# Decode attention of a hybrid step: three of four page groups with keys loaded in turned form, page numbers read ahead

### What does this kernel compute?

```python
def mla_sample(x, cache_ckv, cache_kpe, page_table, w_down, g_q, w_uq, g_kv, w_uk, w_uv, w_o):
    ...
    past_ckv = cache_ckv[page_table].reshape(B, -1, MLA_KV_LORA).astype(c_kv.dtype)
    past_kpe = cache_kpe[page_table].reshape(B, -1, MLA_ROPE).astype(k_pe.dtype)
    ...
    q_lat = jnp.einsum('bthd,rhd->bthr', q_nope, w_uk)
    s = (jnp.einsum('bthr,bkr->bhtk', q_lat, all_ckv)
         + jnp.einsum('bthd,bkd->bhtk', q_pe, all_kpe)).astype(jnp.float32) * MLA_SCALE
    s = jnp.where(key_idx[None, :] <= q_idx[:, None], s, -jnp.inf)
    p = jax.nn.softmax(s, axis=-1).astype(all_ckv.dtype)
    o_lat = jnp.einsum('bhtk,bkr->bthr', p, all_ckv)
    ...
```

### Which lines change?

Group 3 joins the groups whose keys are loaded in turned form, so TensorE, VectorE and ScalarE turn only group 0. Page numbers of pairs 1 and 2 are read between the page loads of pair 0, those of the odd pages that only the key loads need between and behind the page loads of pair 1, and those of pair 3 behind the page loads of pair 2. The key loads are put in another order: the keys of group 3 of pair 0 stand behind the page loads of groups 0 and 1 of pair 1, those of pair 1 behind the page loads of pair 2, and those of pairs 2 and 3 behind the page loads of pair 3.

```diff
--- before.py
+++ after.py
@@ -53,7 +53,7 @@
 GROUPS = PAGES // 4
 CACHES = 4
 C_TS = 6
-LAID = (1, 2)
+LAID = (1, 2, 3)
 KEYS = 4 * PAGE
 
 GH, DK, DV = 4, 128, 256
@@ -509,15 +509,15 @@
         def page_id(eng, b, pg):
             return eng.value_load(table[0:1, PAGES * b + pg:PAGES * b + pg + 1], min_val=0, max_val=N_POOL - 1)
 
-        def odd_pages(eng, bp):
+        def odd_pages(eng, bp, groups=range(GROUPS)):
 
             return {(x, i): page_id(eng, batch_of(x)[0], 4 * batch_of(x)[1] + i)
-                    for x in range(2 * GROUPS * bp, 2 * GROUPS * (bp + 1)) if laid(x) for i in (1, 3)}
-
-        def load_keys(eng, bp, even, odd):
+                    for x in range(2 * GROUPS * bp, 2 * GROUPS * (bp + 1)) if laid(x) and batch_of(x)[1] in groups for i in (1, 3)}
+
+        def load_keys(eng, bp, even, odd, groups):
 
             for x in range(2 * GROUPS * bp, 2 * GROUPS * (bp + 1)):
-                if laid(x):
+                if laid(x) and batch_of(x)[1] in groups:
                     if x >= C_TS:
                         eng.wait_ge(s_score, 2 * (x // 2 - 2))
                     g = batch_of(x)[1]
@@ -538,14 +538,23 @@
                 held = range((b * PAGES + 4 * g) * page_w // W4, ((b * PAGES + 4 * g + 4) * page_w - 1) // W4 + 1)
                 return max(x % HEADS if x < 2 * HEADS else HEADS - 1 for x in held)
 
-            page = None
+            def half_ids(bp, group):
+
+                return [[page_id(eng, b, odd + 2 * i) for i in (2 * group, 2 * group + 1)] for b in (2 * bp, 2 * bp + 1)]
+
+            def ids(bp):
+
+                return [[x for part in of[bp] for x in part[e]] for e in range(2)]
+
+            of = {bp: [] for bp in range(PAIRS)}
+            of[0] = [half_ids(0, g) for g in range(GROUPS)]
+            odds = [{} for _ in range(PAIRS)]
+            if not odd:
+                odds[0] = odd_pages(eng, 0)
+                load_keys(eng, 0, ids(0), odds[0], (1, 2))
             for bp in range(PAIRS):
-                last = page
-                page = [[page_id(eng, b, odd + 2 * i) for i in range(PAGES // 2)] for b in (2 * bp, 2 * bp + 1)]
-                if not odd and bp == 0:
-                    load_keys(eng, 0, page, odd_pages(eng, 0))
-                if not odd and bp >= CACHES // 2:
-                    load_keys(eng, bp - 1, last, odd_pages(eng, bp - 1))
+                if not odd and bp == CACHES // 2:
+                    load_keys(eng, 1, ids(1), odds[1], (1, 2))
                 for g in range(GROUPS):
                     if 2 * bp >= CACHES:
 
@@ -559,9 +568,24 @@
                             eng.wait_ge(s_out, 32)
                         for i in range(2):
                             eng.dma_start(cache[b % CACHES][:, 4 * g + odd + 2 * i, :],
-                                          io["cache"][page[b % 2][2 * g + i]]).then_inc(landed[bp % (CACHES // 2)][g], 16)
+                                          io["cache"][of[bp][g][b % 2][i]]).then_inc(landed[bp % (CACHES // 2)][g], 16)
+                    if bp == 0:
+                        for later in (1, 2):
+                            of[later].append(half_ids(later, g))
+                    if bp == 1 and not odd:
+                        odds[1] |= odd_pages(eng, 1, (g,))
+                        if g == 1:
+                            load_keys(eng, 0, ids(0), odds[0], (3,))
+                if bp == 2:
+                    if not odd:
+                        load_keys(eng, 1, ids(1), odds[1], (3,))
+                        odds[2] = odd_pages(eng, 2)
+                        load_keys(eng, 2, ids(2), odds[2], (1, 2))
+                        odds[3] = odd_pages(eng, 3)
+                    of[3] = [half_ids(3, g) for g in range(GROUPS)]
             if not odd:
-                load_keys(eng, PAIRS - 1, page, odd_pages(eng, PAIRS - 1))
+                load_keys(eng, 2, ids(2), odds[2], (3,))
+                load_keys(eng, 3, ids(3), odds[3], (1, 2, 3))
 
         done = []
         for st, kind in enumerate(stages):
```

### Where does the old version spend its time?

The page is one execution under the profiler, slowest core; times in us unless marked ns, Lnnn a source line. Parts: engine busy times, 40 slices in busy tenths (PEclk is TensorE's granted clock), DMA queues, the critical chain, the costliest instruction groups (busy, mean ns, idle before and its releaser), DMA issues.

```text
span 2338.6 us, 38826 instructions
## 1 busy us (share of the span) xinstructions
PE 2264.6 (97%) x14464; PEld 2039.5 (87%) x14464; DVE 1362.2 (58%) x2781; ACT 997.6 (43%) x2090; POOL 449.2 (19%) x281
## 2 busy tenths in 40 slices
PE   8999999999889999999999999999999999999998
PEld 8999988986546899998889999888999879999887
DVE  5999700596421579981058998004565647999401
ACT  5555422514321645552254555225322445655322
POOL 1000133230312200004320000432344220000232
PEclk9999999999998999999999999999999999999999
DMA  3232422232571323224232223422211323322422
GB/s 128 77 100 95 144 82 72 79 114 81 192 233 63 107 83 101 91 88 142 86 113 77 95 92 100 132 86 86 65 55 55 136 91 122 103 93 91 144 81 86
DMA packets 100296, 237.58 MB, mean 102 GB/s; under 512 B 12268, under 2 KB 29165, under 8 KB 99854
## 3 DMA queue, kind: packets, MB, share of 16 engines
q1 hardware_dynamic: 97038, 224.62, 29.8%
q0 software_dynamic: 3072, 10.49, 1.4%
HBM read 220.17 MB, written 14.89 MB: 101 GB/s over the span
## 4 chain that ended last, share of the span: by engine, by line
PE 82%; DVE 7%; ACT 3%; DMA 3%; SPq 3%; issue 3%; POOL 0%; DVEq 0%; ACTq 0%; POOLq 0%
PE psum L2342 32%; PE psum L2280 7%; PE psum L2282 7%; PE psum L2281 7%; PE psum L2146 6%; PE psum L2148 5%; PE psum L2147 5%; PE psum L2274 2%; PE psum L2273 2%; DMA a_r<-ffn_in 2%; SPq L510 1%; PE psum L2708 1%; ACT y L786 1%; DVE y L1400 1%; SPq L561 1%
## 5 line engine op out<-in xcount | busy, mean ns | idle before, releaser
L1260 POOL TENSOR_TENSOR w_lo<-raw,w_hi 128x1024 fp32r<-128x1024 f32 (+1 forms) x157 | 373.6, 2386 | 1663.7 <-ACT w_hi L772 1663.7
L772 ACT ACTIVATE w_hi<-raw 128x1024 fp32r<-128x1024 f32 (+1 forms) x179 | 187.2, 1048 | 477.7 <-DMA raw<-ffn_out 345.4
L1400 DVE TENSOR_TENSOR y<-psum,g_post 128x512 f32<-128x512 f32 x48 | 32.5, 689 | 546.9 <-ACT y L786 546.3
L2146 PE MATMUL psum<-x_hi,w_hi 128*128 128x256 f32 (+1 forms) x1008 | 303.6, 301 | 0.2
L2148 PE MATMUL psum<-x_hi,w_lo 128*128 128x256 f32 (+1 forms) x1008 | 298.8, 296 | 0.0
L2147 PE MATMUL psum<-x_lo,w_hi 128*128 128x256 f32 (+1 forms) x1008 | 298.8, 296 | 0.0
L2280 PE MATMUL psum<-w_hi,gu 128*128 128x512 f32 x704 | 275.3, 391 | 3.2 <-issue 2.6
L2282 PE MATMUL psum<-w_lo,gu 128*128 128x512 f32 x704 | 274.1, 389 | 0.0
L2281 PE MATMUL psum<-w_hi,gu 128*128 128x512 f32 x704 | 274.0, 389 | 0.0
L2342 PE MATMUL psum<-t_lo,s_hi_r 128*128 128x288 f32 x880 | 259.2, 294 | 0.0
L891 ACT ACTIVATE s_hi_r<-s_r 128x512 fp32r<-128x512 f32 x288 | 178.6, 629 | 121.6 <-DVE s_r L1576 121.3
(11 more groups left out here) (337 smaller groups left out, 5204.2 us busy)
## 6 DMA issues: line engine op xcount, KB each, us to landing
a_r<-ffn_in SPq DMA_DIRECT2D x264, 256.0 KB, 2.8
raw<-ffn_out SPq DMA_DIRECT2D x88, 512.0 KB, 3.6
raw<-ffn_in SPq DMA_DIRECT2D x32, 512.0 KB, 3.7
raw<-gla_in SPq DMA_DIRECT2D x25, 512.0 KB, 3.6
cache<-cache POOLq DMA_DIRECT2D x64, 160.0 KB, 4.9
cache<-cache SPq DMA_DIRECT2D x64, 160.0 KB, 5.6
c_k<-cache_kt SPq DMA_DIRECT2D x64, 128.0 KB, 2.9
a_x<-ffn_in SPq DMA_DIRECT2D x24, 256.0 KB, 2.9
```

The source lines that it names most:

```text
L772: act.activation(w_hi[slot][:, 0:w], raw[slot][:, 0:w], ACT.Copy).then_inc(s_hi, 1)
L1260: pool.tensor_tensor(w_lo[slot][:, 0:w], raw[slot][:, 0:w], w_hi[slot][:, 0:w].bitcast(F32), ALU.subtract).then_inc(s_lo, 1)
L1400: dve.tensor_tensor(dst, y_bank(b, t, half), post_gain(t, half), ALU.mult).then_inc(s_evicted, 1)
L2146: pe.matmul(out, wh, xh, start=start, stop=False)
```

### What were the times without the change?

| what | before |
|---|---|
| median of 3 runs | 2339.55 us |
| the profiled execution's own time | 2340.71 us |
| its span | 2338.6 us |
| mean granted TensorE clock | 0.994 |

### What was predicted before the run?

TensorE was taken to set the pace, stalled in decode attention by the sync queue's order: 10.6 us later step + 1.8 slower matmuls - 1 in pair 3 = 11.4 us over 2339.55, so 2351 us, range 2345 to 2356.

### Did it help?

Run time went up by 0.9%.

| what | before | after |
|---|---|---|
| median of 6 runs each | 2340.55 us | 2363.18 us (2358.68 to 2365.31) |
| ratio, 95% interval | | 1.009 [1.0079, 1.01] |
| the profiled execution's own time | 2340.71 us | 2365.23 us |
| its span | 2338.6 us | 2363.5 us |
| first score matmul to first output-projection matmul | 609.32 to 739.83: 130.5 us | 612.06 to 763.04: 151.0 us |

The change made the kernel 22.6 us slower. I call the stretch of the fifth row the decode stage from here on; its length is the difference of two starts in the timeline, and it grew by 20.5 us.

The account below looks back on a forecast made before the run.

Parts of the forecast that it names:

- That the queue's order decides, and in pair 2 most: Decode attention: the sync queue's order of key loads and page reads sets when pair 2's last group-3 key lands, stalling TensorE.
- The 18 us of waiting: Pair 2's group-3 score step: TensorE, ready about 677 us, stalls some 18 us for keys landing at 695.8.
- the 677 us that it assumed: Pair 2's group-3 score step: TensorE would be ready about 677 us, where before it began the step at 685.21.
- The sum over the queue, 82.7 us: Sync queue, pair 1's pages (610.19 us) to pair 2's last group-3 key: 104 loads 54.1 plus 52 reads 28.6, ending 692.9.
- the forecast 695.8: Pair 2's last group-3 key: issued by 692.9 us, 2.9 us to land, so its score step runs 10.6 us later than before.
- a forecast of 11.4 us: Whole kernel: 10.6 us later step plus 1.8 slower matmuls minus 1 in pair 3, slower by 11.4 us over 2339.55.
- The stalls in pairs 0 and 1 vanish behind this one: Decode attention: TensorE's stalls in pairs 0 and 1 add nothing beyond pair 2's stall of some 18 us.
- About 10 us of turns saved: TensorE, decode attention: eight blocks of turns go, about two of 1.06 us per pair with 0.45 wait between, about 10 us.
- The 1.8 us for slower matmuls: TensorE behind pair 2's stall: the long idle probably costs the slower matmuls again, 1.8 us.
- The 1 us that pair 3 was to give back: Pair 3: last keys wait for a buffer, about cancelling the turns saved there, perhaps giving back 1 us.
- The way to the other side, reads that cost the queue nothing: Pair 2: free page reads start the step 8 us earlier than before, about 2331 us; faster by over 0.2%: chance 0.04.

### Why the prediction had the right sign and half the size

**The main cause.** The change costs 22.6 us because the keys of page group 3, newly loaded instead of turned, reach TensorE too late: it stands 34.4 us for key tiles in the decode stage instead of 8.7, before each of the four score steps of group 3, and three of those waits put the next score matmuls at half speed (eight in 3.68 us instead of 1.92). With group 3 turned again and all the rest of the change kept the kernel took 2332.01 us, 10 less than before; so loading group 3 costs some 33 us and reading ahead returns 10. Two restrictions together make the keys late. One is their place in the in-order sync queue: moving only pair 2's group-3 keys ahead of pair 3's page loads gave 9.2 us of stage, putting all of group 3 on GpSimd's queue 15.2. The other is six key buffers, which let the keys be asked for only when the first score step of their own pair is done: with eight buffers and GpSimd's queue the kernel took 2330.81 us, no wait before a group-3 step left. With eight buffers alone it took 2358.99. Slow transfers add to it in pairs 0 and 1, where the group-3 key loads landed 5.5 to 8.2 us after their issue instead of the 2.9 of the median before, with the DMA engines full at 350 to 360 GB/s; this share is read from the traces, and no run takes it away alone.

**That the queue's order decides, and in pair 2 most: right.** The prediction counted 104 loads and 52 reads from pair 1's page loads to pair 2's last group-3 key and found TensorE stalled for them. The stall is there, 13.83 us before that score step, and taking 16 of those loads out of the way moved the step from 706.27 to 697.98 us. The 18 us of waiting that it gave were 13.83, because TensorE itself came later than the 677 us that it assumed.

**The sum over the queue, 82.7 us: the step that failed.** It multiplied each load by 0.52 and each read by 0.55 us and let the queue wait for nothing. It came out at 692.9 us for the end of the last issue; the trace has 702.96. Of the 10.1 us, 2.4 are a later arrival at pair 1's pages (612.61 instead of 610.19), as all of the stage began 2.7 us later, 1.6 of them by slower matmuls long before it. The other 7.7 are in the queue: 3.1 us of waits (2.4 for the value products of pair 0, 0.7 for a score step), some 0.6 in reads of 0.56 us and more, and the rest issues that took longer than 0.52 us, up to 1.29, most of them where the DMA engines were full. The landing and a gap add 0.4, so the step began 10.5 us later than the forecast 695.8. Against a forecast of 11.4 us and a measured 22.6, that is nearly the whole difference.

**"The stalls in pairs 0 and 1 vanish behind this one": wrong, and the reason for part of it.** The prediction took the queue as a clock that runs by itself. But it waits for TensorE in two places, for free page buffers and free key buffers. Pair 0's group-3 keys landed 7.13 us after issue, not the median's 2.9, TensorE waited 10.37 us and then ran slower, the value products of pair 0 began at 641.9 instead of 628.7 us, and the queue stood before pair 2's pages for them. So a late key delays the loads behind it. In pair 1 that was not all: the buffer for its first group-3 keys came free only at 652.3 us, 1 us before the queue issued them.

**About 10 us of turns saved: right, and hidden.** Eight blocks of 1.06 us and the waits between them did go. Even with queue and buffers out of the way nothing of it was left over reading ahead alone: the kernel with GpSimd's queue and eight buffers took 11.1 us less than before, the one that only reads ahead 10.0. Part of it came back as 4.2 us of waiting for keys and slower matmuls behind it, while the DMA engines moved 357 GB/s at full occupancy from 624 to 650 us; some 3 us are matmuls at a lower clock at the end of the stage (the 32 ahead of the output projection took 6.76 us, and 4.82 with reading ahead alone), and why they were slower is open. The prediction had no term for the 4.2 MB that come on top.

**The 1.8 us for slower matmuls: right in kind, under-sized.** The step of pair 2 and its rotary part lasted 5.1 us (706.27 to 711.38) instead of 2.7, so 2.4. There were also two such stretches before it, where the kernel before had one. The 1 us that pair 3 was to give back was 0.3 in the profiles (38.2 instead of 38.4 us from its first score matmul to the output projection).

**The way to the other side, reads that cost the queue nothing: tried in part.** The idea was that page reads might cost the queue nothing and the time be about 2331 us. Without the reads of odd pages (36 fewer behind pair 0's page loads, the keys of even pages loaded in place of those of the odd ones) the kernel still took 2356.63 us, and a read cost the queue 0.55 us there as before.

The Trainium skill, page "DMA: Bandwidth & Descriptors", section on the anatomy of one DMA, says that a semaphore wait takes place on the issuing sequencer ahead of dispatch, never in the DMA engines. The trace agrees: the sync queue stood 2.4 us at the page loads of pair 2 and issued them only once the value products of pair 0 had begun. The same page's "Specifications" give a limit of some 358 GB/s from HBM for one core; the full stretches of these runs show 357 to 361.

### What carries over to other kernels?

Before moving work from an engine to a load, write out the issuing queue in program order with the price of every read and issue, and put in its waits: for each new load compare the time from when its buffer comes free to when it is wanted (here 5.2 us) with issue plus landing (here 4.2 to 4.6 plus 2.6 to 7), and take the landing from a stretch as full as the one it will stand in, not from the median of the whole program. A queue that waits for the engine it feeds can pass a stall on to the next round, so a sum of its issue times comes out too low (here 82.7 us instead of 90.4). And split a change that bundles two ideas: here reading ahead alone was worth 10 us, and the loading it was meant to help cost some 33.

### What did the runs show of the hardware?

- Reading one page number into a register cost either queue about 0.55 us, as much as issuing a load of 128 or 160 KB (0.52 us on the sync queue, 0.58 on GpSimd's). 28 reads in a row held the sync queue for 15.9 us.
- Loads of 128 KB issued every 0.52 us are about 252 GB/s from one queue; with GpSimd's queue beside it the DMA engines were full at about 360 GB/s. A key load then landed in 5.6 to 7.7 us in the median instead of 2.5 to 3, and single issues on the sync queue took up to 4.0 us instead of 0.33.
- A stall costs twice: TensorE's waits of 3.2 to 13.8 us for keys were each followed by eight score matmuls in 3.0 to 3.7 us instead of 1.9, and the granted clock behind four of them was 0.50 to 0.57.
- The clock can differ between executions of kernels that do the same there: the same 32 matmuls ahead of the output projection, behind 1.03 to 1.04 us of idle time each time, took 4.82 us in one profile and 6.63 to 7.06 in the other seven.
